# Keys of two prefix pairs in one product, and the linear queries' weights inside the first chunks

## The diff under test

Two parts, and a small third one.

1. In the first stage each of the eight chunks also carries its 256 columns of the linear queries' weights "gq", so a chunk is 1040 columns wide and not 784. `stream` adds the six products of "gq" to each chunk, and ScalarE and VectorE round and split those columns by chunk. The whole weight "gq" is no item of its own any more; "mq", "sq", "mem" and all later ones take the place of the item before them. "mq" accumulates in another bank, and "km" and "vm" are rounded and split in two pieces.
2. In the second stage the keys of the pairs 2 and 3, 4 and 5, 6 and 7 are made together: x of both pairs stands in the two slots of `x_hi` and `x_lo`, and one product streams 2 x 256 columns of them past the same weights. A keys' bank then holds one half `a` of two pairs, so it is emptied twice for two pairs, as before, but the second half of the keys now waits for the first to be taken. x of the odd pair is needed four units earlier, so rounding and splitting of x, the values and the takes are laid out anew over the units, and the share of the projections in each half unit comes from a table.
3. In the third stage, the decayed keys of prefix pair 2 are rounded and split ahead of the next decay logarithm's words.

```diff
 VKA = VA + HW
-XW = OWN + VKA
+VKQ = VKA + HW
+XW = OWN + VKQ
...
-    ITEMS = ["gq", "mq", "sq", "mem", "km", "vm", "wk", "gv0", "next"]
-    IN_HALVES = {"gq": 1, "mq": 3, "sq": 5}
+    ITEMS = ["mq", "sq", "mem", "km", "vm", "wk", "gv0", "next"]
+    IN_HALVES = {"mq": 1, "sq": 3}
...
-    LANDS = {"gq": (2, None), "mq": (0, "chunk 1"), "sq": (1, "chunk 3"), "mem": (2, "gq"), "km": (0, "mq"), "vm": (1, "sq"),
+    LANDS = {"mq": (2, None), "sq": (0, "chunk 1"), "mem": (1, "chunk 3"), "km": (0, "sq"), "vm": (1, "mem"),
              "wk": (0, "km"), "gv0": (1, "vm"), "next": (0, "wk")}
...
-        acc_of = {"gk": bank[:, 1, :], "gq": bank[:, 2, :], "mq": v_ps, "sq": kt_ps, "km": bank[:, 3, :], "vm": kt_ps,
+        acc_of = {"gk": bank[:, 1, :], "gq": bank[:, 2, :], "mq": bank[:, 5, :], "sq": kt_ps, "km": bank[:, 3, :], "vm": kt_ps,
                   "sk": v_ps, "gv0": kt_ps}
 
-        BEFORE = {"mq": "sv", "sq": "sv", "vm": "sq", "sk": "mq", "gv0": "vm"}
+        BEFORE = {"sq": "sv", "vm": "sq", "sk": "sv", "gv0": "vm"}
...
+        def gq_chunk(c, *xs):
+            return (chunk_raw(c)[:, 0, OWN + VKA:XW].rearrange("p (a c) -> p a c", a=2),
+                    *(x.rearrange("p (a k c) -> p a k c", a=2, c=P)[:, :, c, :] for x in xs))
...
+            raw, hi = gq_chunk(0, words("gq")[0])
+            nc.scalar.activation(hi, raw, ACT.Copy).then_inc(chunk_rounded, 1)
...
-            round_item("gq")
+                raw, hi = gq_chunk(c, words("gq")[0])
+                nc.scalar.activation(hi, raw, ACT.Copy).then_inc(chunk_rounded, 1)
+            round_item("mq")
             take_decays()
             take("sv")
             turned_decays()
             take("gk")
-            round_item("mq")
+            take("gq")
+            round_item("sq")
             softplus()
-            round_item("sq")
-            take("gq")
             round_item("mem")
             take_g(0)
             take_g(1)
+            take("mq")
             round_item("km")
-            take("mq")
             take("sq")
...
-                pe.wait_ge(chunk_split, split_at(c) - (1 if c else 2))
-                pe.wait_ge(chunk_rounded, 2 * c + 2 if c else 1)
-                for k in range(*CHUNKS[c]):
-                    xs = (x_hi[:, X_OWN, k, :], x_lo[:, X_OWN, k, :])
-                    for i in range(2):
-                        for n, (w, x) in enumerate(three_passes(*(w[:, k, 0:VA] for w in wvka), *xs)):
-                            if k == CHUNKS[c][0] and i == 0 and n == 2:
-                                pe.wait_ge(chunk_split, split_at(c) - (0 if c else 1))
-                            last = nc.tensor.matmul(va_ps[:, i, :], x[:, i * P:(i + 1) * P], w, start=(k == 0 and n == 0),
-                                                    stop=(k == KC - 1 and n == 2))
-                    if k == KC - 1:
-                        last.then_inc(ready, 1)
+                pe.wait_ge(chunk_split, split_at(c) - (2 if c else 3))
+                pe.wait_ge(chunk_rounded, 3 * c + 2 if c else 1)
+                xs = (x_hi[:, X_OWN, c, :], x_lo[:, X_OWN, c, :])
+                for i in range(2):
+                    for n, (w, x) in enumerate(three_passes(*(w[:, c, 0:VA] for w in wvka), *xs)):
+                        if i == 0 and n == 2:
+                            pe.wait_ge(chunk_split, split_at(c) - (1 if c else 2))
+                        last = nc.tensor.matmul(va_ps[:, i, :], x[:, i * P:(i + 1) * P], w, start=(c == 0 and n == 0),
+                                                stop=(c == KC - 1 and n == 2))
+                if c == KC - 1:
+                    last.then_inc(ready, 1)
+                for name, words_ in (("gk", [[w[:, c, VA + a * P:VA + (a + 1) * P] for w in wvka] for a in range(2)]),
+                                     ("gq", [[w[:, (a * KC + c) * P:(a * KC + c + 1) * P] for w in words("gq")] for a in range(2)])):
+                    if name == "gq" or c == 0:
+                        pe.wait_ge(chunk_rounded, 3 * c + 3 if name == "gq" else 2)
                     for a in range(2):
-                        cols = slice(VA + a * P, VA + (a + 1) * P)
-                        if k == a == 0:
-                            pe.wait_ge(chunk_rounded, 2)
-                        for n, (w, x) in enumerate(three_passes(*(w[:, k, cols] for w in wvka), *xs)):
-                            if k == a == 0 and n == 2:
-                                pe.wait_ge(chunk_split, split_at(0))
-                            last = nc.tensor.matmul(acc_of["gk"][:, a * OWN:(a + 1) * OWN], w, x,
-                                                    start=(k == 0 and a == 0 and n == 0), stop=(k == KC - 1 and a == 1 and n == 2),
+                        for n, (w, x) in enumerate(three_passes(*words_[a], *xs)):
+                            if a == 0 and n == 2 and (name == "gq" or c == 0):
+                                pe.wait_ge(chunk_split, split_at(c) - (0 if name == "gq" else 1))
+                            last = nc.tensor.matmul(acc_of[name][:, a * OWN:(a + 1) * OWN], w, x,
+                                                    start=(c == 0 and a == 0 and n == 0), stop=(c == KC - 1 and a == 1 and n == 2),
                                                     skip_group_check=True)
-                    if k == KC - 1:
+                    if c == KC - 1:
                         last.then_inc(ready, 1)
 
...
                     pe.wait_ge(*item_split(name, half))
+                elif name == "km":
+                    if half == 0:
+                        pe.wait_ge(*item_split("mem"))
+                    pe.wait_ge(*item_split("km", half))
                 elif half == 0 and first == 0:
-                    for item in {"km": ("mem", "km"), "sk": ("wk",)}.get(name, (name,)):
-                        pe.wait_ge(*item_split(item))
...
                 whi, wlo = words("wk" if name == "sk" else name)
                 out = acc_of[name][:, half * OWN:(half + 1) * OWN]
                 for k in range(first, end):
...
             for c in range(1, NC):
                 stream(c)
-            run("gq", 0, 0, 4)
+            run("mq", 0, 0, 4)
             turn_decays()
-            run("gq", 0, 4)
+            run("mq", 0, 4)
             logits()
-            run("gq", 1)
-            for name in ("mq", "sq", "km", "vm"):
+            run("mq", 1)
+            for name in ("sq", "km", "vm"):
...
+    PAIRED = range(1, LAST, 2)
+    VALUES_AT = {2: 1} | {4 * j + 1: j + 1 for j in PAIRED} | {4 * j + 5: j + 2 for j in PAIRED if j + 2 < LAST}
+    TAKES_EARLY = {1: (1, 0), 3: (1, 1)} | {4 * j + 2: (j + 1, 0) for j in PAIRED} | {4 * j + 6: (j + 2, 0) for j in PAIRED if j + 2 < LAST}
+    TAKES_EARLY |= {4 * j + 7: (j + 2, 1) for j in PAIRED} | {4 * LAST - 4: (LAST - 1, 1)}
+    TAKES_LATE = {4 * j + 4: (j + 1, 1) for j in PAIRED if j + 2 < LAST} | {4 * LAST - 3: (LAST, 0)}
+    KEYS_AT = {4 * j + 2 * a + 1: j + 1 + a for j in PAIRED for a in range(2)}
+    X_EARLY = {3: [(3, 0), (3, 1)]} | {4 * j + 5: [(j + 3, 0), (j + 3, 1)] for j in PAIRED if j + 2 < LAST}
+    X_EARLY |= {4 * j + 7: [(j + 4, 0)] for j in PAIRED if j + 2 < LAST}
+    X_LATE = {0: [(2, 0)], 1: [(2, 1), (2, 2)], 2: [(2, 3)], 3: [(3, 2), (3, 3)]}
+    X_LATE |= {4 * j + 5: [(j + 3, 2), (j + 3, 3)] for j in PAIRED if j + 2 < LAST}
+    X_LATE |= {4 * j + 7: [(j + 4, 1), (j + 4, 2), (j + 4, 3)] for j in PAIRED if j + 2 < LAST}
     LOW_TURNS = [(LAST - 3, 2), (LAST - 1, 2), (LAST, 1)]
...
+    def key_group(j, h):
+
+        return 1 if j == 1 else j // 2 * 2 + h // 2
+
+    def keys_of(a, half):
+        rows = slice(half * DH, (half + 1) * DH)
+        return rows, 2 * a + half
 
...
-        def round_keys(j):
-            act.wait_ge(kt_ready, j)
-            if j >= 2:
-                act.wait_ge(z_ready, SB_H * (j - 1))
-            for rows, heads in HEAD_ROWS:
-                last = nc.scalar.activation(k_both[rows, j % 2, heads, :], kt_ps[rows, :].rearrange("p (a t) -> p a t", a=2), ACT.Copy)
+        def round_keys(group):
+            act.wait_ge(kt_ready, group)
+            if group == 1:
+                for rows, heads in HEAD_ROWS:
+                    last = nc.scalar.activation(k_both[rows, 1, heads, :], kt_ps[rows, :].rearrange("p (a t) -> p a t", a=2), ACT.Copy)
+            else:
+                j, a = group // 2 * 2 - 1, group % 2
+                act.wait_ge(z_ready, SB_H * j + 2 * a + 2)
+                for half in range(2):
+                    rows, h = keys_of(a, half)
+                    last = nc.scalar.activation(k_both[rows, :, h, :], kt_ps[rows, :].rearrange("p (s t) -> p s t", s=2), ACT.Copy)
             last.then_inc(kt_rounded, 1)
 
...
             if n + 2 < NUNIT:
                 sigmoids(n + 2)
-            if h == 0 and 1 <= j < LAST:
-                take_gla(j, 1)
-            if h == 1 and 1 <= j < LAST:
-                round_keys(j + 1)
-            if h == 2 and j + 1 < NPAIR:
-                take_gla(j + 1, 0)
```

(145 more changed lines are left out.)

62 lines of the change are left out of this document (27 added, 35 removed).

## The program it belongs to

```python
proj = x @ w_in      # GLA q, k, v, gate, low-rank decay; stick-breaking q, k, v, gate; memory q, gate
log_a = log_sigmoid(ga @ w_a2 + b_a) / 16
o_gla = chunked gated linear attention(gq, gk, gv, log_a), then RMSNorm per head        # (T, 512)
o_sb  = stick-breaking attention(sq, sk, sv), strictly causal over the whole prefix     # (T, 256)
o_mem = softmax cross-attention of mq into mem (256 tokens), k/v = mem @ w_mem_kv        # (T, 256)
y = concat(o_gla * silu(gg), o_sb * silu(sg), o_mem * silu(mg)) @ w_out
out = LayerNorm(2 ** 0.25 * x + y)
```

## Baseline

| | |
|---|---|
| time, median of 3 runs | 363.98 us (363.77 to 393.51) |
| the profiled execution: time | 362.8 us |
| the profiled execution: span of the slowest core | 361.0 us (the cores: 360.0 to 361.0) |
| TensorE, matmul | 349.4 us busy (97%), 2783 instructions |
| TensorE, weight load | 340.2 us busy (94%) |
| VectorE | 277.0 us busy (77%), 505 instructions |
| ScalarE | 211.0 us busy (58%), 408 instructions |
| GpSimd | 64.0 us busy (18%) |
| TensorE in the chain that ended last | 85% |
| granted TensorE clock, eight cores | 0.993 to 0.997 of full speed |

### Profiler output for the unedited kernel

The page is one execution under the profiler, slowest core; times in us unless marked ns, Lnnn a source line. Parts: engine busy times, 40 slices in busy tenths (PEclk is TensorE's granted clock), DMA queues, the critical chain, the costliest instruction groups (busy, mean ns, idle before and its releaser), DMA issues.

```text
span 361.0 us, 7012 instructions; the slowest of 8 cores (360.0 to 361.0 us)
## 1 busy us (share of the span) xinstructions
PE 349.4 (97%) x2783; PEld 340.2 (94%) x2783; DVE 277.0 (77%) x505; ACT 211.0 (58%) x408; POOL 64.0 (18%) x82
## 2 busy tenths in 40 slices
PE   7989999999999999999999999999999999999991
PEld 6989999999999999999999999988999899999881
DVE  3759999685888767777697765999988787797556
ACT  3577789774555444464544546444589899691322
POOL 8601000021000000000011002726622423100002
PEclk9999999999999999999999999999999999999997
DMA  7987334331030210301203003333489788830003
GB/s 200 305 309 243 121 119 123 111 91 51 1 118 1 63 55 2 118 0 30 89 2 119 0 7 112 118 118 92 143 245 303 251 251 259 215 118 0 2 0 116
DMA packets 7819, 41.70 MB, mean 116 GB/s; under 512 B 873, under 2 KB 1418, under 8 KB 3820
## 3 DMA queue, kind: packets, MB, share of 16 engines
q1 hardware_dynamic: 7356, 40.74, 36.0%
q10 hardware_dynamic: 432, 0.52, 0.4%
HBM read 40.21 MB, written 1.05 MB: 114 GB/s over the span
## 4 chain that ended last, share of the span: by engine, by line
PE 85%; ACT 4%; DMA 4%; DVE 3%; POOL 1%; issue 1%; SPq 0%; DVEq 0%; ACTq 0%; POOLq 0%
PE bank L1771 40%; PE bank L648 11%; PE bank L1892 8%; PE bank L1958 6%; PE bank L1819 4%; PE bank L1808 4%; DMA gate<-in_w_own 2%; PE bank L1785 2%; PE bank L1786 2%; PE bank L712 2%; DMA x_raw<-in_first 2%; PE bank L1916 1%; PE bank L676 1%; PE bank L1876 1%; PE bank L1935 1%
## 5 line engine op out<-in xcount | busy, mean ns | idle before, releaser
L1771 PE MATMUL bank<-wvka_hi,x_hi 128*128 128x272 f32 (+1 forms) x224 | 65.2, 291 | 0.0
L1771 PE MATMUL bank<-wvka_hi,x_lo 128*128 128x272 f32 (+1 forms) x224 | 64.0, 286 | 0.0
L1771 PE MATMUL bank<-wvka_lo,x_hi 128*128 128x272 f32 (+1 forms) x224 | 63.8, 285 | 0.0
L1141 ACT ACTIVATE keep<-bank 128x512 f32<-128x512 f32 x28 | 16.7, 598 | 50.3 <-PE bank L1786 50.3
L1430 DVE TENSOR_TENSOR_SCAN prod<-keep,carry 128x256 f32<-128x256 f32 x56 | 44.1, 828 | 0.0
L1446 DVE TENSOR_TENSOR wT_lo<-bank,wT_hi 128x512 fp32r<-128x512 f32 (+1 forms) x32 | 21.5, 673 | 27.7 <-ACT wT_hi L1172 27.4
L1771 PEld LDWEIGHTS bank<-wvka_hi,x_lo 128*128 128x128 f32 x224 | 42.3, 189 | 0.0
L1771 PEld LDWEIGHTS bank<-wvka_hi,x_hi 128*128 128x128 f32 x224 | 42.3, 189 | 0.0
L1771 PEld LDWEIGHTS bank<-wvka_lo,x_hi 128*128 128x128 f32 x224 | 42.3, 189 | 0.0
L1172 ACT ACTIVATE wT_hi<-bank 128x512 fp32r<-128x512 f32 (+1 forms) x32 | 18.7, 584 | 35.6 <-PE bank L1808 35.5
L1892 PE MATMUL bank<-kd_hi,x_hi 128*128 128x256 f32 x112 | 31.8, 284 | 1.0 <-DVE kd_lo L1517 1.0
(11 more groups left out here) (339 smaller groups left out, 1082.2 us busy)
## 6 DMA issues: line engine op xcount, KB each, us to landing
x_raw<-in_xT SPq DMA_DIRECT2D x7, 1024.0 KB, 5.2
x_raw<-in_x_pre SPq DMA_DIRECT2D x5, 1024.0 KB, 5.5
x_raw<-in_w_gate SPq DMA_DIRECT2D x4, 1024.0 KB, 5.3
wo_raw<-in_w_out SPq DMA_DIRECT2D x4, 1024.0 KB, 9.2
x_raw<-in_w_gv SPq DMA_DIRECT2D x3, 1024.0 KB, 5.6
x_raw<-in_w_own SPq DMA_DIRECT2D x4, 512.0 KB, 9.9
x_raw<-in_w_mem SPq DMA_DIRECT2D x2, 1024.0 KB, 6.6
x_own<-in_x_pre SPq DMA_DIRECT2D x2, 1024.0 KB, 6.3
```

Of the source, the lines that this page charges most:

```text
L1141: last = nc.scalar.activation(buf[:, s], z, ACT.Sigmoid, scale=scale)
L1771: last = nc.tensor.matmul(out, a, b, start=start, stop=stop)
```

## A guess before measuring

The prediction took TensorE, busy for 97% of the span, to bound the kernel: 363.98 - 0.9 - 1.2 - 0.5 + 0.6 = 362.0 us, 8 times in 10 between 360.2 and 364.4 us.

## Timing with the edit

The kernel now needs 1.3% more time.

| | before | after |
|---|---|---|
| time, median | 363.64 us (6 runs) | 368.30 us (6 runs: 367.17 to 368.47) |
| ratio, 95% interval | | 1.013 [1.0114, 1.0146] |
| profiled execution, span of the slowest core | 361.0 us | 366.5 us |
| spans of the eight cores | 360.0 to 361.0 us | 363.0 to 366.5 us |
| granted TensorE clock, eight cores | 0.993 to 0.997 | 0.985 to 0.995 |

A forecast was written before the change was run, and what follows sets the result against it.

The forecast's parts named there:

- the removed wait of 0.9 us: First stage: TensorE's wait for the low words of "gq" behind the chunks should go, -0.9 us.
- The wait at chunk 1: First stage: TensorE's 0.6 us wait stays, since that chunk arrives later by about what the added products fill.
- small waits of the second stage: Second stage: +0.6 us allowed in all, as the second half of the keys may start only when the first is taken.
- The wide keys products: Second stage: 144 wide products replace 288 narrow ones, 0.008 us saved each, 1.2 us less.
- The third stage, with the decayed keys' words earlier: Third stage: the 1.0 us wait for kd_lo should lose about half, -0.5 us.
- strongest way to the other side: Second stage: VectorE about 1 us late at every half of the paired keys, six halves cost 6 us, ending about 367.4 us; no separate chance given.

## Looking back

### Why the prediction was wrong

The prediction was 362.0 us, a small gain; the kernel took 368.3 us against 363.6 us.

**The main cause.** In the first stage VectorE had no slack, and the new order made a gap of 4 us in its list. On the slowest core 4.0 of the 5.7 us by which TensorE's last product came later arose in the first stage; the changed first stage alone, with the old rest, cost 3.9 us. That the missing slack is real was shown in the kernel before: one added VectorE operation of 2.3 us, with no other transfer, product or operation changed, cost 2.6 us. Where the gap in the changed kernel came from is read from its trace and not shown by a run: the decays can be turned only when all chunks are through, the chunks hold 48 products more, so on the slowest core the turned decays came at 28.4 us and not at 22.6 us. ScalarE stood for them, the rounding of "sq" stood behind them, and VectorE did 1.3 us of work between 27 and 32 us where it had done 4.8 us. ScalarE had been as full there before (4.89 of 5 us); whether it has slack was not tried by itself.

**The step that failed.** The prediction took the first stage as bound by TensorE alone, because TensorE was busy in every stretch, and booked the removed wait of 0.9 us as a gain: "ScalarE and VectorE have finished the next item by then". It costed the order of the products and not what the move does to VectorE's list. The rows for it were in the trace before: VectorE was busy 14.4 of the 15 us between 42 and 57 us, and it ended the low words of "wk" at 53.93 us while TensorE began on them at 53.98 us; on all eight cores the distance was 0.05 to 0.06 us. The wait of 0.9 us itself stood on one core of eight, so it was worth less than the term even if nothing else had moved. The wait at chunk 1, which was to stay, grew from 0.6 to 1.7 us on the slowest core. In place of -0.9 us the first stage cost +3.9 us. A list of waits doesn't show an engine that arrives just in time.

**The first theory after the result fell too.** TensorE's one large wait, 2.8 us for "km", looked like a matter of order: "sq", "mem" and "km" behind the decays. With "sq" put ahead the ratio to the kernel before was still 1.010, and with all three put ahead still 1.010. With the products of "gq" taken behind the chunks it was 1.013, though the turned decays then came 3.4 us earlier than in the changed kernel, on the mean of eight cores: their lateness alone doesn't explain the loss of every order. In each the idle time moved to other items. Between 22 and 57 us TensorE on one core was busy 35.0 us before, 32.22 us in the changed kernel, 32.15 us with "sq" ahead and 32.20 us with all three ahead; it did 296, 259, 271 and 271 matmuls, so the new orders got back a third of the lost work, about what the half clock had taken (14 matmuls in 3 us where another core did 28). Removing the wait that shows did not remove the loss, and the traces of the other orders show gaps on VectorE too. With the 48 products taken out of the chunks, TensorE was 2.2 us behind the kernel before as soon as the chunks were through. Which part each of the causes has in the changed kernel (the longer chunks, the words of "gq" in eight operations of 0.42 us in place of two of 1.23 us, "km" landing in a place that comes free later) was not told apart.

**The second cause, not in the prediction's sum.** The prediction set aside 0.6 us for small waits of the second stage and looked for them at the keys' bank. There was none: no wait for the keys' bank stands in the trace. What came was one wait of 1.9 us near 260 us. GpSimd's four subtractions of 4.6 to 5.1 us, in which VectorE's copies and scans stand, moved closer together: 6.4 us between the two pairs of them where it had been 9.5 us. With the third one given to VectorE, where it took 2.27 us, the wait vanished on all eight cores, and the ratio to the kernel before fell from 1.013 to 1.0065. That the first pair came later because the paired keys free the slots of the last x and of the keys' weights later is read from the code and was not tried by itself.

**The clock.** Behind the two waits TensorE ran at half clock, on five and on two of the eight cores, about 3 us each time and over 6 us on two cores; the slowest core had both falls. The prediction had no term for it. Behind the wait of 1.9 us the fall cost 1.5 us more: 192.7 us against 191.2 us for the second stage. In the first stage it cost less than that, and with the first stage changed alone nothing that shows: the cores that kept their clock waited 0.7 to 1.2 us for VectorE's words of "wk" in place of it and were no earlier. In the order that spread the first wait over three shorter ones, of at most 1.3 us, the clock stayed at its full level there.

**What was right.** The wide keys products saved what was said: with the 1.9 us wait removed the second stage took 189.2 us against 190.4 us, 1.2 us less (said: 1.2 us). The third stage, with the decayed keys' words earlier, became 0.6 us shorter (said: 0.5 us); only 0.3 us of that is the wait for them, from 1.0 to 0.7 us, so the size is in part luck. The wait at the chunks for the words of "gq" did go. These gains, 2.6 us in the sum, were lost to the first stage and to the wait near 260 us. The prediction's strongest way to the other side, VectorE late at every half of the paired keys, ended at 367.4 us, near the 368.3 us measured; no such wait came, so that nearness is luck.

The Trainium skill, "Perfetto Trace Analysis", section "Optimization Strategy", says that a kernel can have several regimes, in which the most contended engine changes over time. In the trace before, the first stage differs so from the whole: VectorE was busy 32.07 of 35 us there (92%) and 77% over the span, beside a TensorE that was never idle in these 35 us.

### What to carry to other kernels

Where one engine is busy throughout a stretch, compare the end of each input with the start of its use before calling that engine the only bound: with a difference of 0.05 us and a busy list before it, a delay on the other engine can come back in full, as the added 2.3 us did. A move of products changes when an engine with a fixed order is fed; look for a value that much of its later work stands behind, here the turned decays. When a wait vanishes in one place and the work done in the stretch hardly rises, the wait was a symptom; count the products for it, since a stretch at half clock looks busy. And look at a wait on every core before booking it as a gain.

### What the runs showed of the hardware

- TensorE's clock fell to 0.50 behind waits of 2.8 us on five of eight cores (about 3 us on three of them, over 6 us on two) and behind waits of 1.9 us on two of eight in the same execution; in the kernel with only the second and third stage changed it fell behind the 1.9 us wait on four of eight.
- While GpSimd subtracted 128 x 2048 float32 elements (4.6 to 5.1 us), a VectorE copy of 128 x 2 elements lasted 3.98 to 4.47 us in place of 0.17 us, and a VectorE subtraction out of a PSUM bank kept its 0.68 us; VectorE itself needs 2.27 us for the same subtraction.
- Products of 256 and 512 columns started 0.120 and 0.230 us apart, so doubling the width saved 0.010 us in 0.240.
